# Sums of squares in a decoder layer's norms: eight matmuls of ones against seven VectorE additions and one matmul

### What is the reference?

```python
def rms_norm(x, g):
    xf = x.astype(jnp.float32)
    y = xf * lax.rsqrt(jnp.mean(xf * xf, axis=-1, keepdims=True) + EPS)
    return (y * g.astype(jnp.float32)).astype(x.dtype)
...
    for l in range(DEPTH):              # one layer; x is 8 x 4096 x 1024
        h = rms_norm(x, ffn1_norm_g[l])
        x = x + 0.5 * swiglu(h, ffn1_w_gate[l], ffn1_w_up[l], ffn1_w_down[l])
        h = rms_norm(x, mix_norm_g[l])
        proj = h @ w_in[l]
        ...
        x = x + jnp.concatenate([y_a, y_b], axis=-1) @ w_out[l]
        h = rms_norm(x, ffn2_norm_g[l])
        x = x + 0.5 * swiglu(h, ffn2_w_gate[l], ffn2_w_up[l], ffn2_w_down[l])
        x = rms_norm(x, final_norm_g[l])
```

### What does the change do?

The additions are steps of their own (add, 1 to 7) in VectorE's program. Each adds the next square tile to a running sum in fp32 in the norm's rstd buffer; the seventh writes the total as bf16 over the first square tile, and one matmul of ones reads that. The first addition waits until the norm that used this rstd buffer before has been scaled, a wait that stood before the logarithm. In the feed-forwards the group that holds the root weighs 1 in the merge, where it weighed 8.

```diff
...
@@ -229,8 +229,21 @@
 
 
 
+def square(ni, k):
+
+    return [("sq", ni, k)] + ([("add", ni, k - 1)] if k > 1 else [])
+
+
+def root(ni):
+    return [("add", ni, 7), ("ones", ni), ("ln", ni), ("rt", ni)]
+
+
+def scaled(ni):
+    return [("hn", ni, k) for k in range(8)]
+
+
 def norm_steps(ni):
-    return [("sq", ni, k) for k in range(8)] + [("ones", ni), ("ln", ni), ("rt", ni)] + [("hn", ni, k) for k in range(8)]
+    return [s for k in range(8) for s in square(ni, k)] + root(ni) + scaled(ni)
 
 
 def ffn_groups(n, pre=None, mid=None, post=None):
@@ -247,9 +260,9 @@
                 G[-1][1].append(("t", n, f))
         if pre is not None:
             if 1 <= f <= 4:
-                G[-1][1].extend([("sq", pre, 2 * f - 2), ("sq", pre, 2 * f - 1)])
+                G[-1][1].extend(square(pre, 2 * f - 2) + square(pre, 2 * f - 1))
             if f == 6:
-                G.append((8, [("ones", pre), ("ln", pre), ("rt", pre)]))
+                G.append((1, root(pre)))
             if 8 <= f < 16:
                 G[-1][1].append(("hn", pre, f - 8))
     G[-1][1].append(("act", n, NF - 1))
@@ -259,17 +272,17 @@
             if p == 1 and d:
                 G[-1][1].append(("dr", n, d - 1))
             if p == 4 and d and post is not None:
-                G[-1][1].append(("sq", post, d - 1))
+                G[-1][1].extend(square(post, d - 1))
             if mid is not None and d < 2 and p in (2, 4, 6, 8):
-                G[-1][1].append(("sq", mid, 4 * d + p // 2 - 1))
+                G[-1][1].extend(square(mid, 4 * d + p // 2 - 1))
             if mid is not None and d >= 4 and p in (5, 8):
                 G[-1][1].append(("hn", mid, 2 * (d - 4) + p // 7))
         if mid is not None and d == 2:
-            G.append((8, [("ones", mid), ("ln", mid), ("rt", mid)]))
+            G.append((1, root(mid)))
     G[-1][1].append(("dr", n, 7))
     if post is not None:
-        G[-1][1].append(("sq", post, 7))
-        G.append((8, [("ones", post), ("ln", post), ("rt", post)]))
+        G[-1][1].extend(square(post, 7))
+        G.append((1, root(post)))
         for k in range(4):
             G.append((1, [("hn", post, 2 * k), ("hn", post, 2 * k + 1)]))
     return G
@@ -430,13 +443,13 @@
     n3 = 4 * b + 2
     if b >= 0:
         for d in range(8):
-            L += [("om", b, d), ("oa", b, d), ("sq", n3, d)]
+            L += [("om", b, d), ("oa", b, d)] + square(n3, d)
     if b == 7:
-        return L + norm_steps(n3)[8:]
+        return L + root(n3) + scaled(n3)
     for i, j in enumerate(QK_COLS):
         L += [("pj", b + 1, j, p) for p in range(4)] + [("qsq", b + 1, j)]
         if b >= 0 and i == 1:
-            L += [("ones", n3), ("ln", n3), ("rt", n3)]
+            L += root(n3)
         if i:
             L += [("bd", b + 1, QK_COLS[i - 1]), ("qk", b + 1, QK_COLS[i - 1])]
         if b >= 0 and i >= 2:
@@ -703,10 +716,8 @@
             claim(("ss", ni), "M" if ni % 4 == 2 else "A", "ln", ni)
             if ni == 0:
                 q.wait_ge(*S["memset"].at("ones"))
-            for k in range(8):
-                q.wait_ge(*S["sq"].at(ni, k))
-                mm = pe.matmul(psb[bank_of["ss", ni]][:, :], lhsT=onesm[:, :], rhs=norm_source(ni)[:, k, :], start=k == 0, stop=k == 7)
-            mm.then_inc(*S["ssum"].up(ni))
+            q.wait_ge(*S["add"].at(ni, 7))
+            pe.matmul(psb[bank_of["ss", ni]][:, :], lhsT=onesm[:, :], rhs=norm_source(ni)[:, 0, :], start=True, stop=True).then_inc(*S["ssum"].up(ni))
 
         def gate(n, f, p):
             if p == 0:
@@ -975,24 +986,11 @@
 
         def ln(ni):
             q.wait_ge(*S["ssum"].at(ni))
-            if ni >= 4:
-                q.wait_ge(*rstd_read[ni])
             act.activation(out=rstd[ni % 2][:], in_=psb[bank_of["ss", ni]][:, :], func=AF.Ln, scale=1.0 / D, bias=EPS).then_inc(*S["ln"].up(ni))
 
         def rt(ni):
             q.wait_ge(*S["ln"].at(ni))
             act.activation(out=rstd[ni % 2][:], in_=rstd[ni % 2][:], func=AF.Exp, scale=-0.5).then_inc(*S["rt"].up(ni))
-
-
-        rstd_read = {}
-        before = {}
-        for s in PLAN:
-            if s[0] == "ln":
-                ni = s[1]
-                if ni % 2 in before:
-                    old = before[ni % 2]
-                    rstd_read[ni] = S["xf"].at(old // 4, 7) if old % 4 == 3 else S["h"].at(old, 7)
-                before[ni % 2] = ni
 
         def tanh(n, f):
             i = NF * FFN_PLACE[n] + f
@@ -1112,6 +1110,17 @@
 
     def vector_program(q):
         v = q.e
+
+
+        rstd_read = {}
+        before = {}
+        for s in PLAN:
+            if s[0] == "ln":
+                ni = s[1]
+                if ni % 2 in before:
+                    old = before[ni % 2]
+                    rstd_read[ni] = old
+                before[ni % 2] = ni
 
         def setup():
             v.memset(onesm[:], 1.0).then_inc(*S["memset"].up("ones"))
@@ -1147,6 +1156,18 @@
                     q.wait_ge(*S["tabs0"].at(g, ti))
                     v.scalar_tensor_tensor(out=table[1][0:np_, g, :, :], in0=src, scalar=8.0, in1=table[0][0:np_, g, :, :],
                                            op0=ALU.mult, op1=ALU.subtract).then_inc(*S["tabs"].up(g, ti))
+
+        def add(ni, k):
+
+            src, total = norm_source(ni), rstd[ni % 2][:]
+            if k == 1 and ni in rstd_read:
+                old = rstd_read[ni]
+                q.wait_ge(*(S["xf"].at(old // 4, 7) if old % 4 == 3 else S["h"].at(old, 7)))
+            if k > 1:
+                q.wait_ge(*S["add"].at(ni, k - 1))
+            q.wait_ge(*S["sq"].at(ni, k))
+            v.tensor_tensor(out=src[:, 0, :] if k == 7 else total, in0=total if k > 1 else src[:, 0, :], in1=src[:, k, :],
+                            op=ALU.add).then_inc(*S["add"].up(ni, k))
 
         def hn(ni, k):
             b = ni // 4
...
```

More of the change, by code:

```diff
@@ L168 @@
     "memset tabmm tabcp tabs0 tabs wst hbmm hbias "
-    "sq ssum ln rt h xf gate up th t act dmm dn "
+    "sq add ssum ln rt h xf gate up th t act dmm dn "
     "pj u cs qsq bd qln qex qk pv pr vg vss vsc vwc gat gatf vln vex vn gmm gadd gm "
@@ L1352, in vector_program @@
         setup()
-        walk(dict(tabs=tabs, hn=hn, t=t_step, act=act_step, dr=dr_step, qk=qk, vw=vw, vn=vn, gadd=gadd, hadd=hadd, kc32=kc32_step, kct=kct,
+        walk(dict(tabs=tabs, add=add, hn=hn, t=t_step, act=act_step, dr=dr_step, qk=qk, vw=vw, vn=vn, gadd=gadd, hadd=hadd, kc32=kc32_step, kct=kct,
                   vc=vc, p1=p1, p2=p2, p3=p3, wc=wc, sw=sw, oa=oa))
```

### What did one profiled run look like?

The page is one execution under the profiler, slowest core; times in us unless marked ns, Lnnn a source line. Parts: engine busy times, 40 slices in busy tenths (PEclk is TensorE's granted clock), DMA queues, the critical chain, the costliest instruction groups (busy, mean ns, idle before and its releaser), DMA issues.

```text
span 3322.6 us, 59172 instructions; the slowest of 8 cores (3296.8 to 3322.6 us)
## 1 busy us (share of the span) xinstructions
PE 3058.5 (92%) x19200; PEld 1501.4 (45%) x19578; DVE 1291.9 (39%) x2863; ACT 1626.3 (49%) x2867; POOL 232.1 (7%) x440
## 2 busy tenths in 40 slices
PE   4978999999779999999999999989999899899998
PEld 1434444444334544444444544445444455455533
DVE  3345343544224443442534424334243332433242
ACT  1243342445125552465426664277642777577731
POOL 2311222001110000010000100000000000000000
PEclk9999999999889999999999999999999999999999
DMA  8999999447993435443452443524345232322244
GB/s 160 167 170 212 214 161 172 115 146 166 214 194 106 136 112 162 122 133 100 139 147 84 130 122 117 156 71 120 105 119 155 68 98 76 120 62 66 70 140 130
DMA packets 236433, 436.67 MB, mean 131 GB/s; under 512 B 29259, under 2 KB 52043, under 8 KB 234860
## 3 DMA queue, kind: packets, MB, share of 16 engines
q1 hardware_dynamic: 176172, 317.59, 32.6%
q0 software_dynamic: 56256, 112.05, 19.6%
q10 hardware_dynamic: 3712, 3.21, 0.3%
HBM read 455.07 MB, written 62.44 MB: 156 GB/s over the span
## 4 chain that ended last, share of the span: by engine, by line
PE 78%; DMA 7%; ACT 6%; issue 4%; DVE 3%; SPq 1%; POOL 0%; ACTq 0%; DVEq 0%; another core or an unknown queue 0%; POOLq 0%
PE psb L719 16%; PE psb L742 16%; PE psb L729 16%; PE psb L876 9%; PE psb L902 5%; PE psb L878 4%; PE psb L756 3%; PE psb L928 3%; PE psb L816 2%; ACT PT L1096 2%; DMA W<-wu 2%; DMA W<-wd 2%; DMA W<-scr_w 1%; PE psb L708 1%; PE psb L772 1%
## 5 line engine op out<-in xcount | busy, mean ns | idle before, releaser
L1096 ACT ACTIVATE PT<-psb 128x512 bf16<-128x512 f32 x1452 | 845.8, 597 | 375.8 <-PE psb L876 191.0
L719 PE MATMUL psb<-hF,W 128*128 128x512 bf16 x2731 | 749.3, 384 | 34.1 <-DVE hF L1160 26.4
L729 PE MATMUL psb<-hF,W 128*128 128x512 bf16 x2743 | 741.8, 381 | 12.4 <-DVE th L1166 4.5
L742 PE MATMUL psb<-actT,W 128*128 128x512 bf16 x2727 | 697.2, 381 | 7.5 <-issue 2.2
L1166 DVE SCALAR_TENSOR_TENSOR th<-th,psb 128x512 f32<-128x512 f32 x352 | 241.5, 686 | 633.1 <-ACT th L1002 632.5
L1002 ACT ACTIVATE th<-psb 128x512 f32<-128x512 f32 x352 | 210.1, 597 | 544.0 <-PE psb L719 535.2
L876 PE MATMUL psb<-QS,KS 128*128 128x512 bf16 x993 | 377.8, 381 | 36.8 <-ACT PT L1096 35.0
L719 PEld LDWEIGHTS psb<-hF,W 128*128 128x128 bf16 x2816 | 256.7, 98 | 290.2 <-issue 53.9
L902 PEld LDWEIGHTS psb<-Vs,PT 128*128 128x128 bf16 x4224 | 268.2, 98 | 246.0 <-issue 11.5
L729 PEld LDWEIGHTS psb<-hF,W 128*128 128x128 bf16 x2816 | 254.8, 98 | 254.9 <-issue 19.0
L742 PEld LDWEIGHTS psb<-actT,W 128*128 128x128 bf16 x2816 | 252.8, 98 | 243.7 <-issue 8.0
(11 more groups left out here) (159 smaller groups left out, 2530.1 us busy)
## 6 DMA issues: line engine op xcount, KB each, us to landing
W<-scr_wg SPq DMA_DIRECT2D x264, 256.0 KB, 2.8
W<-scr_wu SPq DMA_DIRECT2D x264, 256.0 KB, 2.8
W<-scr_wd SPq DMA_DIRECT2D x192, 256.0 KB, 2.7
W<-wg POOLq DMA_DIRECT2D x88, 256.0 KB, 7.9
W<-wu POOLq DMA_DIRECT2D x88, 256.0 KB, 8.3
W<-scr_wd SPq DMA_DIRECT2D x96, 192.0 KB, 2.4
W<-scr_wfm SPq DMA_DIRECT2D x72, 256.0 KB, 3.8
W<-wd POOLq DMA_DIRECT2D x64, 256.0 KB, 10.8
```

The lines of the kernel that those rows point to most:

```text
L719: mm = pe.matmul(psb[bank_of["gate", n, f]][:, :], lhsT=wt[:, k, :], rhs=hF[:, k, :], start=k == 0, stop=k == 7)
L729: mm = pe.matmul(psb[bank_of["up", n, f]][:, :], lhsT=wt[:, k, :], rhs=hF[:, k, :], start=k == 0, stop=k == 7)
L742: mm = pe.matmul(psb[bank_of["dn", n, d]][:, :], lhsT=wt[:, f - 8 * s, :], rhs=actT[:, f, :], start=f == 0, stop=f == NF - 1)
L1096: act.activation(out=PT[t % 4][:, :], in_=psb[bank_of["sc", t]][:, :], func=AF.Exp, scale=0.125).then_inc(*S["ex"].up(t))
```

### How fast was the old version?

| what | value |
|---|---|
| median time | 3322.78 us (3321.63 to 3520.44, 3 runs) |
| profiled execution | 3324.1 us, span of its slowest core 3322.6 us |
| TensorE matmul (PE) busy | 3058.5 us, 92% |
| VectorE (DVE) busy | 1291.9 us, 39% |
| ScalarE (ACT) busy | 1626.3 us, 49% |
| chain that ended last | PE 78%, DMA 7%, ACT 6%, issue 4%, DVE 3% |
| DMA share, first 400 us | 0.93 and 1.01 (two halves) |
| DMA share, 1200 to 2800 us | 0.36 to 0.43 |

### What happened to the run time?

Change in run time: -0.38%.

The changed kernel takes 3313.65 us (median of 12 runs) beside 3324.34 us for the kernel before; the ratio is 0.9962, 95% interval 0.9950 to 0.9974, so about 12.6 us. The mean of its eight core spans is 3296.2 us, in the profiled execution before it was 3309.8.

A forecast was written before the change was run, and what follows sets the result against it. The prediction took TensorE, busy for 92% of the span, to bound the kernel. A gain of 26 us less a loss of 8 us made 18 us gained, so 3304 us, with a range of 3288 to 3322.

The forecast's parts named there:

- 21 norms: Norms in gate and up, down, and after output projections, seven each: 1.51 us gained per norm; 17 counted, 26 us.
- the other 11: Nine behind a feed-forward's last down tile, the first norm, the one before the last feed-forward: last square decides, no gain.
- 11 x 0.75 = 8 us lost: Last addition, 0.69 us, and a hand-over enter the chain between square and matmul in 11 norms: 8 us lost.
- The rival: VectorE additions ahead of tanh products delay TensorE 2 us in 23 norms, 46 us lost; slower by over 2%: 0.04.

### Why was the prediction right in total and wrong in two terms?

The forecast was 3304 us, 18 to 19 us of gain; measured were 3313.65 us and a ratio of 0.9962, some 12.6 us. The main cause of the measured gain was not in the forecast at all. It is the group of the root counting 1 instead of 8 where feed-forward and attention are merged: with the additions kept and this weight put back to 8 the kernel took 3317.35 us, ratio 1.0 (0.9989 to 1.001), and with the weight set to 1 and eight matmuls kept in every norm the mean of the eight core spans fell by 7.2 us (3304.3 to 3297.1, medians over the runs). The swap of seven matmuls for seven additions, which the forecast was about, came to 0 to 2 us on balance: about 22 to 27 us gained in some norms, 22 to 26 lost in others. That the total fell into the range is luck: a loss forecast 14 to 18 us too small and an uncounted gain of 7 to 13 us nearly made up for each other.

- **In 21 norms TensorE has other matmuls to fill in, and 17 of them, behind the opening 400 us, give 26 us: right in its mechanism, with a wrong count.** With the additions in those 21 alone the mean core span was 3274.6 us, 22.5 below a kernel with the same order and eight matmuls everywhere (26.7 in the profiled executions). But in the trace of the kernel before only one of the 21 lies in the first 400 us, at 150 us (of the other 11, two do, at 19 and 176 us); counted so, the term would have been 20 x 1.51 = 30 us. What took the rest wasn't traced.
- **The chain of the other 11 grows by 0.75 us each: right for the chain.** The last addition takes 0.69 us, and at the last norm the matmul starts 0.94 us behind the square's end where it started 0.14 us behind it. From the last down matmul to the first of the output projection it is 0.7 to 1.0 us more in seven blocks.
- **11 x 0.75 = 8 us lost: the mis-sized term.** Putting those 11 norms back to matmuls gave 21.6 us of mean core span (25.9 in the profiled executions). Three things were left out. (a) The first norm costs 7 to 8 us, not 0.75: VectorE is held by its set-up, which waits for constants until 41 us or later, and seven additions at 0.86 us a step, a matmul and the root now stand behind that wait, where the root used to be done at 25 us. With this norm alone put back the kernel took 3297.83 us, ratio 0.9928. (b) The seven matmuls that were taken away as worthless had kept TensorE busy. In the 2.46 us of idling that replaced them the granted clock fell in 19 of 40 output projections: weights follow at 0.43 us instead of 0.216, the 1.2 GHz level instead of the 2.4 GHz one, and such a projection takes 15.0 us instead of 13.4. With seven matmuls of no use put back into the wait, 0 of 40 were slow and the projections took 4.5 us less in sum; the kernel took 3297.95 us, ratio 0.9936, about 9 us less than the changed kernel; the other half of that lies in the opening and isn't theirs. (c) At the norm ahead of the last feed-forward both effects add up: the first gate matmul starts 0.95 us later, and the granted clock then stays at the lower level for 13.7 us on every core, against 6.8 us on seven cores and 10.2 on one with the norm put back to matmuls. From the last output projection to the end of that feed-forward it took 127.78 us, and 125.62 with the norm put back (126.93 in the kernel before, where four cores had the lower clock for 10.2 us). The parts that stand out sum to about 21 us (8.4 to the first gate matmul, 7 x 0.8, 19 x 1.6 / 8 = 3.8, 2.2, and 0.8 at the end). The profiled executions differ by 5 us more; these lie ahead of the end of the first output projection, where the profiled changed kernel was 5 to 6 us behind two kernels with the same first norm, for a reason that is open.
- **The weight in the merge: the term left out.** The diff has it, and the forecast gave it no time. With it alone the mean core span fell by 7.2 us; that kernel's timed ratio, 0.9981 (0.9941 to 1.002), doesn't prove it, but eight of its nine runs lie below all 14 of the kernel before by that span, and with the weight put back the gain was gone. With the additions kept the weight is worth 7.7 us by the same measure and 12.6 by the ratios; the two kernels were timed in different sessions, between which the kernel before itself moved by 4 to 5 us. In both pairs of kernels the idle time ahead of ScalarE's exponentials falls by 24 to 28 us and the scores wait 5 to 7 us less for them. Which displaced steps do it is open.
- **The rival, that the additions would hold up tanh products and attention steps and cost 3350 us: rightly put aside.** VectorE went from 39% to 43%, and of the 31.7 us that 21 norms could give 22.5 to 26.7 came.

The Trainium skill, "TensorE: Matmul & The Clock Gate", section "Wait — 56ns, not 53.3ns?", gives 426.7 ns from start to start for 512 columns at the low level and 215.7 at the high one; the trace agrees with 0.43 and 0.216 us. The Trainium skill, "VectorE: DVE Perf Modes", section "The TRN2 errata", gives 691 ns for an addition of 512 fp32 elements; the trace agrees: the six groups of additions here have medians of 683 to 691 ns.

### What carries over to other kernels?

Work that an engine does while it waits anyway, as the seven early matmuls at a feed-forward's end, costs nothing on the path, so taking it away gains nothing; and where it is matmuls, look at the granted clock of the stretch behind the wait: where it fell here, the projection took 1.6 us longer, twice what the longer chain cost. Moving work to an engine with room puts it behind everything that stands earlier in that engine's order, as the set-up here: look at what it waits for at the place of the new work. A change that also touches weights of a scheduler is two changes, to be measured apart: here nothing that is clear of noise was left of the gain with the old weight. And single profiled executions can mislead: by them the weight alone was worth 12.8 us, by the medians over the runs beside each other 7.2.

### What did the runs show that was not expected?

The same idle time of 2.46 us was followed by the lower clock in 19 of 40 places and not in the other 21, on cores that run the same program; idle times of 0.95 us at the same place (with seven matmuls in the wait) were followed by it in none of 40. And one group's weight in the merge, with the work unchanged, moved the mean core span by 7.2 us, nearly five norms' worth of saved matmuls at 1.51 us.
